# Low-part subtractions of the mixer's activations: from GpSimd to VectorE, with the recurrences reordered

**Trace summary.** One profiled execution on the slowest core, in us unless ns is written; L12 is line 12 of the kernel. 1 busy time (PEld: TensorE's weight loads), 2 busy tenths in 40 slices (PEclk: granted clock), 3 DMA queues, 4 the chain that ended last, 5 costly groups with the idle time before them and its releaser, 6 DMA issues.

```text
span 1160.3 us, 15756 instructions
## 1 busy us (share of the span) xinstructions
PE 1121.6 (97%) x5215; PEld 915.6 (79%) x5215; DVE 692.4 (60%) x1143; ACT 441.6 (38%) x674; POOL 541.1 (47%) x413
## 2 busy tenths in 40 slices
PE   7998899999999999999999999989999999999996
PEld 5887688888888888787777777778888888888786
DVE  6979566776666642223777777665766666651113
ACT  5374343323323323333565555444322322332221
POOL 4447854444444455554323323164544444455552
PEclk9999999999999999999999999999999999999998
DMA  8372232323322323332322222122322322323302
GB/s 271 112 226 73 73 113 90 107 90 99 100 90 98 101 93 107 108 108 79 138 76 74 75 88 73 37 92 91 109 91 93 106 90 93 105 91 108 107 20 73
DMA packets 37588, 115.08 MB, mean 99 GB/s; under 512 B 4752, under 2 KB 7440, under 8 KB 37552
## 3 DMA queue, kind: packets, MB, share of 16 engines
q1 hardware_dynamic: 35376, 110.41, 28.6%
q10 hardware_dynamic: 2176, 4.19, 1.1%
HBM read 112.19 MB, written 6.59 MB: 102 GB/s over the span
## 4 chain that ended last, share of the span: by engine, by line
PE 34%; issue 32%; POOL 22%; DVE 1%; POOLq 0%; ACT 0%; DVEq 0%; ACTq 0%
POOL wl L324 12%; PE bank L1084 11%; PE bank L1085 11%; PE bank L1086 11%; POOL wl L323 10%; DVE x L1077 0%; POOL yl L352 0%; PE bank L1270 0%; POOLq L321 0%; DVE rec L831 0%; DVE expm L830 0%; PE bank L1269 0%; DVE rec L841 0%; DVE vg L854 0%; POOLq L379 0%
## 5 line engine op out<-in xcount | busy, mean ns | idle before, releaser
L323 POOL TENSOR_TENSOR wl<-raw,wh 128x512 fp32r<-128x512 f32 x191 | 252.0, 1319 | 590.3 <-ACT wh L402 590.3
L1084 PE MATMUL bank<-xh,wh 128*128 128x512 f32 x1008 | 401.1, 398 | 12.4 <-DVE xl L706 6.5
L1086 PE MATMUL bank<-xh,wl 128*128 128x512 f32 x1008 | 394.0, 391 | 0.0
L1085 PE MATMUL bank<-xl,wh 128*128 128x512 f32 x1008 | 393.8, 391 | 0.0
L402 ACT ACTIVATE wh<-raw 128x1024 fp32r<-128x1024 f32 x191 | 202.1, 1059 | 393.0 <-PE bank L1086 347.2
L324 POOL TENSOR_TENSOR wl<-raw,wh 128x512 fp32r<-128x512 f32 x191 | 268.6, 1406 | 0.0
L1084 PEld LDWEIGHTS bank<-xh,wh 128*128 128x128 f32 x1008 | 190.0, 188 | 56.1 <-issue 9.1
L1086 PEld LDWEIGHTS bank<-xh,wl 128*128 128x128 f32 x1008 | 190.1, 189 | 40.6
L1085 PEld LDWEIGHTS bank<-xl,wh 128*128 128x128 f32 x1008 | 190.3, 189 | 37.0
L1084 PE MATMUL bank<-ah,wh 128*128 128x512 f32 (+1 forms) x357 | 136.2, 381 | 0.0
L1085 PE MATMUL bank<-al,wh 128*128 128x512 f32 (+1 forms) x357 | 134.4, 376 | 0.0
(11 more groups left out here) (194 smaller groups left out, 1149.2 us busy)
## 6 DMA issues: line engine op xcount, KB each, us to landing
raw<-weights SPq DMA_DIRECT2D x191, 512.0 KB, 3.3
bias_scratch<-ext_scratch SPq DMA_DIRECT2D x1, 4096.0 KB, 19.0
bias<-bias_scratch ACTq DMA_DIRECT2D x8, 512.0 KB, 3.7
x<-x_in SPq DMA_DIRECT2D x8, 256.0 KB, 5.7
out<-x SPq DMA_DIRECT2D x4, 384.0 KB, 2.9
raw<-weights SPq DMA_DIRECT2D x2, 256.0 KB, 3.4
out<-x SPq DMA_DIRECT2D x2, 256.0 KB, 2.2
lng<-ln_g SPq DMA_DIRECT2D x1, 256.0 KB, 9.9
```

The lines of the kernel that those rows point to most:

```text
L323: nc.gpsimd.tensor_tensor(low[:, 0:FIRST], raw[:, c % RAW, 0:FIRST], high[:, 0:FIRST], ALU.subtract)
L1084: nc.tensor.matmul(dst, w_hi_part, m_hi, start=first, stop=False)
L1085: nc.tensor.matmul(dst, w_hi_part, m_lo, start=False, stop=False)
L1086: return nc.tensor.matmul(dst, w_lo_part, m_hi, start=False, stop=last)
```

**Timings so far.**

| what | value |
|---|---|
| time, median of 3 runs | 1165.27 us (1162.18 to 1166.35) |
| the profiled execution's own time | 1162.18 us |
| its span in the profile | 1160.3 us |
| PE busy | 1121.6 us, 97% of the span |
| VectorE (DVE) busy | 692.4 us, 60% |
| ScalarE (ACT) busy | 441.6 us, 38% |
| GpSimd (POOL) busy | 541.1 us, 47% |
| PE busy in 80 to 100, 100 to 120, 120 to 140 us | 18.26, 15.21, 17.93 us |
| VectorE busy in the same three | 19.00, 18.93, 8.37 us |
| GpSimd busy in the same three | 16.46, 13.30, 15.83 us |

**Reference program.**

```python
z = h @ w_in
a_x, a_g, b_u, b_v = jnp.split(z, 4, axis=-1)
a_x = causal_dwconv(a_x, conv_w, conv_b)
y_a = rg_lru(a_x, ...) * jax.nn.gelu(a_g)            # h[t] = a[t] * h[t-1] + u[t]
y_b = spatial_gating(jax.nn.gelu(b_u), jax.nn.gelu(b_v), ln_g, ln_b, w_s, b_s)
x = x + jnp.concatenate([y_a, y_b], axis=-1) @ w_out
x = x + conv_ffn(rms_norm(x, norm_ffn[0]), ...)
x = x + chunk_band_attention(rms_norm(x, norm_attn[0]), ...)
x = x + conv_ffn(rms_norm(x, norm_ffn[1]), ...)
return rms_norm(x, norm_final)
```

**Patch.** The twelve subtractions (`v_split_lo`, `y_split_lo`) leave GpSimd's program and enter VectorE's, with the same operands. In VectorE's program `recurrence(1)` moves from ahead of the SGU to behind the projection's evacuation of unit 15, and `recurrence(2)` and `recurrence(3)` behind those of units 16 and 17. GpSimd's program keeps only the weight units from there on, and its loop starts at turn 0, where the units 18 to 23 were written out before.

```diff
--- before.py
+++ after.py
@@ -342,16 +342,6 @@
             for c in range(3, U_AG0):
                 split_lo(c)
 
-            def v_split_lo(n):
-                pool.wait_ge(v_hi, n + 1)
-                nc.gpsimd.tensor_tensor(mxl[:, n], vg[:, n], mxh[:, n], ALU.subtract).then_inc(v_lo, 1)
-
-            def y_split_lo(s):
-                y = Y_ORDER[s]
-                pool.wait_ge(y_hi, s + 1)
-                nc.gpsimd.tensor_tensor(yl[:, y], (rec if y < MT_A else vg)[:, y % MT_A], yh[:, y],
-                                        ALU.subtract).then_inc(y_lo, 1)
-
             pool.wait_ge(raw_in[U_SGU % RAW], 16 * (U_SGU // RAW + 1))
             pool.wait_ge(w_lo, U_AG0)
             nc.gpsimd.memset(raw[CHUNK:P, U_SGU % RAW].rearrange("p (g i) -> p g i", g=GROUPS)[:, :, 0:CHUNK],
@@ -359,24 +349,9 @@
 
             pool.wait_ge(sgu_masked, 1)
             split_lo(U_AG0)
-            v_split_lo(0)
-            v_split_lo(1)
-            split_lo(U_SGU)
-            v_split_lo(2)
-            v_split_lo(3)
-            split_lo(U_AG1)
-            split_lo(U_AG1 + 1)
-            for s in range(4):
-                y_split_lo(s)
-            split_lo(U_AG1 + 2)
-            assert U_OUT == 3 * RAW
-            y_split_lo(4)
-            for m in range(1, MT_A):
-                split_lo(U_OUT + m - 1)
-                y_split_lo(4 + m)
-            for c in range(U_OUT + MT_A - 1, 4 * RAW):
+            for c in range(U_SGU, 3 * RAW):
                 split_lo(c)
-            with pool.Fori(1, UNITS // RAW - 3) as turn:
+            with pool.Fori(0, UNITS // RAW - 3) as turn:
                 for c in range(3 * RAW, 4 * RAW):
                     split_lo(c, turn)
 
@@ -830,8 +805,15 @@
                 link(tt(expm[:, m], expm[:, m], axc[:, m], ALU.mult))
                 link(nc.vector.tensor_tensor_scan(rec[:, m], decay[:, m], expm[:, m], 0.0, ALU.mult, ALU.add))
 
+            def v_split_lo(n):
+                dve.wait_ge(v_hi, n + 1)
+                tt(mxl[:, n], vg[:, n], mxh[:, n], ALU.subtract).then_inc(v_lo, 1)
+
             recurrence(0)
-            recurrence(1)
+            v_split_lo(0)
+            v_split_lo(1)
+            v_split_lo(2)
+            v_split_lo(3)
             scaled_out(U_BU + 1, gu[:, 1])
             scaled_out(U_BU + 2, gu[:, 2])
 
@@ -839,6 +821,11 @@
 
                 dve.wait_ge(gelu_g, m + 1)
                 tt(rec[:, m], rec[:, m], axp[:, 0:T], ALU.mult).then_inc(y_prod, 1)
+
+            def y_split_lo(s):
+                src = rec if Y_ORDER[s] < MT_A else vg
+                dve.wait_ge(y_hi, s + 1)
+                tt(yl[:, Y_ORDER[s]], src[:, Y_ORDER[s] % MT_A], yh[:, Y_ORDER[s]], ALU.subtract).then_inc(y_lo, 1)
 
             for gp in range(GROUPS // 2):
                 for half in range(2):
@@ -865,14 +852,17 @@
                 if gp == 0:
                     scaled_out(U_BU + 3, gu[:, 3])
             scaled_out(U_AG0, axp[:, 0:T])
-            recurrence(2)
+            for s in range(4):
+                y_split_lo(s)
             gated_product(0)
-            recurrence(3)
             for m in range(1, MT_A):
 
                 dve.wait_ge(y_prod, 4 + m)
                 scaled_out(U_AG1 + m - 1, axp[:, 0:T])
+                recurrence(m)
+                y_split_lo(3 + m)
                 gated_product(m)
+            y_split_lo(3 + MT_A)
 
             def residual_tiles(first_unit, stage):
                 for m in range(KT):
```

**Outcome.** New time over old: 1.0056, so slower.

The changed kernel took 1171.48 us (median of 6 runs, 1169.45 to 1172.1); the kernel before took 1165.12 us beside it (6 runs). The ratio is 1.0056, with a 95% interval of 1.0045 to 1.0068. The profiled execution took 1172.31 us, with a span of 1170.4 us; that of before was the fastest of its runs, so the two profiles lie 10.1 us apart where the medians lie 6.4 us apart.

What follows compares the result with a forecast made beforehand. The prediction took TensorE to bound the span, except in the mixer, where it waits for low parts. Terms: +1.6 us late, +1 us slow matmuls, -0.6 us fast case, +2 us; forecast 1167.0 us, range 1162.0 to 1171.0 us.

Steps and rivals of the forecast that it cites:

- TensorE waits in the mixer for low parts: Mixer: TensorE waits 5.9 us for weights, 1.7 us for the SGU's input, 0.9 us for the output; at most 8.5 us recoverable.
- The wait for weights shrinks by 1 to 2 us: Mixer: TensorE's 4.4 us wait shrinks by 1 to 2 us, since the weights' low parts come sooner.
- Taking recurrence 1 from ahead of the SGU pays for the SGU's four subtractions: VectorE ahead of the SGU: removing recurrence(1) offsets four added subtractions of about 0.7 us each alone.
- VectorE's own work behind the SGU is 15.5 us: Before the output's seventh low part: seven subtractions, three recurrences, four evacuations and three gated products on VectorE, 15.5 us.
- Slowing beside GpSimd adds about 5 us: VectorE behind the SGU: instructions beside GpSimd's subtractions take up to twice their time, about 5 us more.
- The seventh low part comes near 135 us: Mixer's output: VectorE delivers it near 135 us against GpSimd's 133.4 us; TensorE's wait grows from 0.9 to 3 or 4 us.
- Slow matmuls cost perhaps 1 us more: TensorE behind the longer wait for the output's low part: slow matmuls add perhaps 1 us.
- 0.6 us less for a fast case: Whole sum: about 0.6 us taken off to allow for a fast case.
- The strongest way to the other side: Mixer: no mutual slowing, seventh low part by 131 us, 2 to 3 us saved per first wait; over 0.5% faster given 0.06.

Runs made afterwards that it cites:

- second comparison: The changed kernel, unaltered, run again with a second profile beside the kernel before on the same chip: 1171.85 us, ratio 1.0042 (1.0025 to 1.0059).

**Why the prediction was wrong.**

The prediction was 1167.0 us, 1.7 us slower, with a range up to 1171.0 us; measured were 1171.48 us against 1165.12 us, 6.4 us slower (0.56%), and 0.42% in a second comparison.

**Main cause.** Of the 6.4 us, 4.2 us lie in the mixer, in the stretch from the first affine step of the SGU's norm to the first residual addition ("the mixer stretch": 54.95 us before, 59.12 us after). What sets its end is the seventh low part of the mixer's output, that of the third recurrence tile: TensorE waited 0.9 us for it before, and 5.0 us in the changed kernel. The stretch can be cut at the end of the SGU's last product on VectorE and at the end of that seventh subtraction (us):

| kernel | start to SGU's end | to the seventh low part | to the residual addition | sum |
|---|---|---|---|---|
| before | 30.25 | 18.15 | 6.55 | 54.95 |
| recurrences late, nothing else changed | 26.49 | 17.76 | 6.55 | 50.80 |
| twelve subtractions on VectorE, recurrences early | 30.15 | 18.42 | 6.50 | 55.07 |
| both: the changed kernel | 28.59 | 22.40 | 8.13 | 59.12 |
| both, output's subtractions back on GpSimd | 29.20 | 17.77 | 8.07 | 55.04 |
| both, SGU's subtractions back on GpSimd | 25.76 | 22.40 | 8.84 | 57.00 |
| both, GpSimd's weight subtractions cut | 28.49 | 15.40 | 6.50 | 50.39 |

The middle part grew from 18.15 to 22.40 us, and only where the output's subtractions are on VectorE and the recurrences late. There each turn over a recurrence tile has its subtraction and its gated product running while GpSimd makes a weight unit's low part: 1.59 and 1.76 us instead of 0.69 us each, a turn of 6.02 us. With GpSimd's weight subtractions of those turns cut to 8 of 512 columns and VectorE's program left as it was, a turn took 4.05 us; the kernel took 1160.89 us against 1164.02 us for the one before. So 7.0 of the 22.4 us are slowing beside GpSimd. With the late order alone the kernel was 0.31% faster than before, and with the subtractions on VectorE in the early order it was the same (ratio 1.0004). Only both together lose. The late order alone is not free of the slowing: its turn of four instructions took 5.58 us. But its subtractions run on GpSimd beside VectorE's chain and not in it.

The Trainium skill states the sharing on its page "SBUF — State Buffer", section "SBUF: two separate sides": a VectorE instruction with two SBUF inputs and a GpSimd instruction that reads SBUF exclude each other for a whole instruction, and the one that starts first holds the path. By that rule the trace agrees: VectorE's subtraction, 0.69 us alone, started 1.05 us into a GpSimd subtraction, and ended 0.55 us after it; that GpSimd subtraction itself began inside VectorE's scan, and took 2.09 us where 1.27 us is its shortest. The evacuation from PSUM, which has one SBUF input, kept its 0.69 us inside a GpSimd subtraction in the kernel before:

```profile
129.34 0.69 DVE L770 TENSOR_TENSOR axp<-bank,rstd 128x512 f32<-128x512 f32 x1
...
128.71 1.74 POOL L323 TENSOR_TENSOR wl<-raw,wh 128x512 fp32r<-128x512 f32 x1
```

Point by point:

- *TensorE waits in the mixer for low parts, and nowhere else does the change act.* The first half was right; the mixer stretch grew by 4.2 us. **The second half put a term at nothing**: 2.2 us of the 6.4 us lie elsewhere, 0.7 us of the 4.9 us in the second comparison. The runs do not show what causes them (see below).
- *The wait for weights shrinks by 1 to 2 us.* The sign was right, the size too small: the 4.4 us wait went altogether. The low part of unit 17 ended 2.6 us sooner, measured from the start of the stretch, and TensorE, held up in the SGU, came to it some 1.9 us later.
- *Taking recurrence 1 from ahead of the SGU pays for the SGU's four subtractions.* Right: the SGU's end came at 28.59 instead of 30.25 us of the stretch, 1.7 us sooner, where about 0.7 us were expected.
- *VectorE's own work behind the SGU is 15.5 us.* Right. With GpSimd's work beside it cut, it took 15.4 us from the end of the SGU to the seventh low part.
- *Slowing beside GpSimd adds about 5 us.* **This term was mis-sized.** It added 7.0 us: 2.2 us at the four subtractions of the SGU's tiles (4.69 against 2.51 us), 4.8 us in the three turns. An instruction was taken to cost up to twice its time beside GpSimd, as a scan of 2.17 us against 1.23 us suggested; subtraction and gated product took about 2.3 and 2.5 times as long. And it is no scatter: ScalarE makes the weights' high part right behind the output tile's, GpSimd follows it, and so GpSimd's two halves fall on the same two VectorE instructions in each turn.
- *The seventh low part comes near 135 us instead of 133.4 us, 1.6 us late.* It came at 138.3 us; less the 2.3 us by which this run's start lay behind, 136.0 us, 2.6 us late. The SGU's end, 0.9 us earlier than the forecast had it, hid part of the 2.0 us by which the slowing was mis-sized.
- *Slow matmuls cost perhaps 1 us more.* Too small: from the seventh low part to the residual addition the stretch took 8.13 us instead of 6.55 us, 1.6 us more. Behind the 5.0 us wait seven matmuls started some 0.43 us apart instead of 0.23 us; the granted clock was 0.50, its 1.2 GHz level. The kernel before had seven as slow (0.50 from 121.7 to 124.2 us), but behind its 4.4 us wait for weights, ahead of the last wait. TensorE's busy time in the stretch grew by 2.5 us (48.88 against 46.35 us for the same 214 matmuls), as the SGU's products too ran at 0.50, behind waits of 2.1 and 1.1 us, where before they ran at 1.00. That part did not delay the end: from there to the seventh low part VectorE stood idle for no more than 0.13 us at a time, and TensorE then waited for VectorE.
- *0.6 us less for a fast case.* Nothing supports this allowance, and the sum should have stood without it.
- *The strongest way to the other side: neither engine slows the other, about 1159 us.* That is what the cut of GpSimd's work gave (1160.89 us), but only with the work taken away.

The forecast sum was 1.6 + 1.0 - 0.6 = 2.0 us; in the same terms the runs show 2.6 + 1.6 + 0 in the mixer, and 2.2 us outside it, 6.4 us. The direction was right, the mechanism right in the mixer and its terms too small; by the medians the largest single miss is the part outside the mixer, which nothing here explains.

What stays open: the 0.7 to 2.2 us outside the mixer. Attention took 1.1 us longer in both profiles of the changed kernel, with one wait for the transposed probabilities of 1.38 us where 0.51 us stood. Behind attention TensorE waited 2.86 us for weights in both kernels, but only the changed one then ran at 0.84 of full speed for 10 us; other variants, faster ones too, also showed a lower clock there. From the first residual addition to the end the changed kernel took 1024.0 and 1023.9 us in its two profiles and the kernel before 1020.4 us, but with the late order alone, a faster kernel, it was 1023.6 us: such a length is no mark of the change. Why a later phase answers to a shift of the earlier one was not shown. Nor did a run cut GpSimd's work in the kernel before; the 4.25 us by which the middle part grew are thus not split between more slowing and VectorE's own longer chain.

**What to carry to other kernels.**

Count an engine's program as a chain with its neighbour's instructions in it: where a full VectorE has instructions with two SBUF inputs, price each at what it takes beside GpSimd (here 1.6 to 1.8 us, not 0.7 us), if the semaphores make both start in the same part of every turn. Test a change of place and a change of order one at a time and together: here the order alone gave 0.31%, the place alone nothing, and both together lost 0.56%, so neither single test would have told the outcome. Relieving an engine that delays the bottleneck (the wait of 4.4 us for weights went) gained nothing here, as the work went to an engine that had to deliver next.

**What the runs showed of the hardware.**

How much VectorE is slowed beside GpSimd went by phase and not by load. In the changed kernel GpSimd was busy for 6.14 us of the 10 us from 128 us, and each of three subtractions on VectorE took 1.57 to 1.59 us. With the subtractions on VectorE and the recurrences early GpSimd was busy for 7.21 us of the same 10 us, and the three took 0.91, 0.69 and 0.93 us. GpSimd pays as well: its half unit took 2.09 us beside VectorE, against 1.27 us at its shortest; GpSimd's spans are rough.

A wait of TensorE can cost more than its length, and its length does not tell how much. The changed kernel's wait of 5.0 us was followed by seven matmuls about 0.43 us apart instead of 0.23 us, about 1.4 us on top; with the SGU's subtractions back on GpSimd a wait of the same 5.04 us was followed by 11. A wait of 2.8 us was followed by seven such matmuls (granted clock 0.50) with the output's subtractions back on GpSimd, and by a granted clock of 1.00 with the late order alone.
